# Hybrid decoder block on eight cores: MLP down-projection weights cast inside DRAM ahead of the MLP, squares in eight pieces, and a changed order of two loads

### Which function is being tuned?

```python
hn = rms_norm(h, norm1_g[l])
proj = hn @ w_in[l]                       # q, k, v, u, z
attn = mixture_of_dilations(q, k, v, slopes).reshape(B, S, A)   # 12 heads of 64
gmlp = chunked_spatial_gating(u, z, ...).reshape(B, S, Gw)
mixed = jnp.concatenate([rms_norm(attn, attn_out_g[l]), rms_norm(gmlp, gmlp_out_g[l])], axis=-1)
h = h + mixed @ w_out[l]
hn = rms_norm(h, norm2_g[l])
h = h + jnp.square(jax.nn.relu(hn @ w_ff1[l])) @ w_ff2[l]       # 1024 -> 4096 -> 1024
return rms_norm(h, final_norm_g)
```

### Which lines change?

- All 16 blocks of `w_ff2` are cast by DRAM-to-DRAM transfers of GpSimd's queue into `w2s`, whose rows are now padded to 2112 elements: two blocks in each of passes 8, 9 and 10, four in pass 11, and six in tile 0 (before ff1 groups 8, 12, 16, 20, 24 and 28).
- Tile 0 reads W2b from `w2s` as the other tiles do, and the stores from W2b are gone.
- The squares of the mixed rows (128x4096) are done as eight operations of 128x512.
- The x rows of tile 0 are loaded ahead of the last values (`load_values(11, 2)`) and not behind them.

```diff
--- before.py
+++ after.py
@@ -94,7 +94,7 @@
     ident_d = din("ident", [128, 128])
     out_d = nc.dram_tensor("out", [4096, 1024], F32, kind="ExternalOutput").ap()
     w1s = nc.dram_tensor("w1s", [8, 128, 2, 2112], BF16, kind="Internal").ap()
-    w2s = nc.dram_tensor("w2s", [2, 8, 128, 4, 512], BF16, kind="Internal").ap()
+    w2s = nc.dram_tensor("w2s", [2, 8, 128, 2112], BF16, kind="Internal").ap()
     kh = nc.dram_tensor("kh", [128, 4, 6, 512], BF16, kind="Internal").ap()
     ks = nc.dram_tensor("ks", [6, 128, 2048], BF16, kind="Internal").ap()
     vs = nc.dram_tensor("vs", [6, 6144, 192], BF16, kind="Internal").ap()
@@ -270,7 +270,7 @@
     va_in = [sem("va_in%d" % i) for i in range(3)]
     dn_in, rdn_done, recs_out, rec_in = sem("dn_in"), sem("rdn_done"), sem("recs_out"), sem("rec_in")
     w1s_out = [sem("w1s_out%d" % i) for i in range(8)]
-    w2s_out = [sem("w2s_out%d" % i) for i in range(NW2)]
+    w2s_out = [sem("w2s_out%d" % i) for i in range(16)]
     ks_out = [sem("ks_out%d" % i) for i in range(2)]
     kh_in = [sem("kh_in%d" % i) for i in range(2)]
     fill_mm, pj_done = sem("fill_mm"), sem("pj_done")
@@ -287,7 +287,6 @@
     h1_done, ss2_done, r2_done, hn2_done, hn2T_done = sem("h1_done"), sem("ss2_done"), sem("r2_done"), sem("hn2_done"), sem("hn2T_done")
     W1_in = [sem("W1_in%d" % i) for i in range(NW1 + 2)]
     W2_in = [sem("W2_in%d" % i) for i in range(NW2)]
-    W2c_in = [sem("W2c_in%d" % i) for i in range(NW2)]
     ff1_mm, relu_done, aT_done, ff2_mm, h2_done = sem("ff1_mm"), sem("relu_done"), sem("aT_done"), sem("ff2_mm"), sem("h2_done")
     ssf_done, ssft_done, rf_done, ot_done = sem("ssf_done"), sem("ssft_done"), sem("rf_done"), sem("ot_done")
     out_sem = [sem("out_st%d" % i) for i in range(2)]
@@ -465,12 +464,6 @@
         return old[-1] if old else None
 
     W1_N = {n: 16 * len([m for m in range(n + 1) if w1_buf(m) == w1_buf(n)]) for n in range(64)}
-
-    W2_N = {n: 16 * len([m for m in range(0 if n < 16 else 16, n + 1) if m % NW2 == n % NW2]) for n in range(128)}
-
-    def w2_arrived(eng, n):
-
-        eng.wait_ge((W2c_in if n < 16 else W2_in)[n % NW2], W2_N[n])
 
     def f1_bank(f):
 
@@ -631,7 +624,6 @@
             if P + 1 < 12:
                 load_halo_keys(P + 1)
             if P == 11:
-                load_values(P, 2)
                 break
             if P == 7:
                 sp.wait_ge(att_out, 96)
@@ -664,17 +656,11 @@
         def issue_w2(T, u):
             n = T * 16 + u
             h, g = units2[u]
-            if n < 32:
-                sp.wait_ge(w2s_out[u % NW2], 16 * (u // NW2 + 1))
-                if u < NW2:
-                    sp.wait_ge(w2s_out[(n - NW2) % NW2], 16 * ((n - NW2) // NW2 + 1))
-            sp.wait_ge(ff2_mm, (n - NW2 + 1) * 4)
-            sp.dma_start(out=W2b[n % NW2][:], in_=w2s[h, g]).then_inc(W2_in[n % NW2], 16)
-
-        def store_w2(u):
-            h, g = units2[u]
-            w2_arrived(sp, u)
-            sp.dma_start(out=w2s[h, g], in_=W2b[u % NW2][:]).then_inc(w2s_out[u % NW2], 16)
+            if n < 16:
+                sp.wait_ge(w2s_out[u], 16)
+            if n >= NW2:
+                sp.wait_ge(ff2_mm, (n - NW2 + 1) * 4)
+            sp.dma_start(out=W2b[n % NW2][:].rearrange("p c n -> p (c n)"), in_=w2s[h, g, :, 0:2048]).then_inc(W2_in[n % NW2], 16)
 
         def load_x(T, blk):
             row0 = T * 512 + blk * 128
@@ -691,6 +677,7 @@
         sp.wait_ge(fill_mm, FILL_IX[("pj", 11, 0, 3)] + 1)
         for blk in range(4):
             load_x(0, blk)
+        load_values(11, 2)
         sp.dma_start(out=g2bc[:], in_=g2_d).then_inc(g2_in, 16)
         sp.wait_ge(pv_mm, 264)
         issue_w1(0, 0)
@@ -709,6 +696,8 @@
         issue_w1(0, 6)
         issue_w1(0, 7)
         store_att(11)
+        for u in range(NW2):
+            issue_w2(0, u)
         sp.wait_ge(att_out, 192)
         sp.dma_start(out=gfbc[:], in_=gf_d).then_inc(gf_in, 16)
         for T in range(8):
@@ -722,18 +711,12 @@
             for u in range(NW2 if T else 0):
                 issue_w2(T, u)
             for u in range(NW2, 16):
-                if T == 0:
-                    if u == NW2:
-                        for u0 in range(NW2):
-                            store_w2(u0)
-                    store_w2(u)
-                else:
-                    issue_w2(T, u)
+                issue_w2(T, u)
                 if T < 7 and u < 9:
                     issue_w1(T + 1, u - NW2)
                 if u == 9 and T + 2 < 8:
                     sp.wait_ge(h1_done, (T + 1) * 16)
-                    sp.wait_ge(sq_done, T + 1)
+                    sp.wait_ge(sq_done, 8 * T + 8)
                     sp.dma_start(out=mixT[T % 2][:], in_=mixs[T + 2]).then_inc(mixT_in[T % 2], 16)
         for blk in range(4):
             store_out(7, blk)
@@ -805,21 +788,16 @@
         def cast_w1(i, a):
             gp.dma_start(out=w1s[i, :, a, 0:2048], in_=w_ff1[i, :, 4 * a:4 * a + 4, :].rearrange("p c n -> p (c n)")).then_inc(w1s_out[i], 16)
 
-        def load_w2(u):
-            h, g = units2[u]
-            if u < NW2:
-                if u == 0:
-                    gp.wait_ge(attn_done, 96)
-            else:
-                gp.wait_ge(ff2_mm, (u - NW2 + 1) * 4)
-                gp.wait_ge(w2s_out[u % NW2], 16 * (u // NW2))
-            gp.dma_start(out=W2b[u % NW2][:], in_=w_ff2[h, g]).then_inc(W2c_in[u % NW2], 16)
+        def cast_w2(i):
+            h, g = units2[i]
+            gp.dma_start(out=w2s[h, g, :, 0:2048], in_=w_ff2[h, g].rearrange("p c n -> p (c n)")).then_inc(w2s_out[i], 16)
 
         def square_attn(T):
             gp.wait_ge(mixT_in[T % 2], 16 * (T // 2 + 1))
             if T > 0:
                 gp.wait_ge(fill_mm, FILL_IX[("sm", T - 1, 0, 0)] + 1)
-            gp.tensor_tensor(out=sq[:], in0=mixT[T % 2][:], in1=mixT[T % 2][:], op=ALU.mult).then_inc(sq_done, 1)
+            for c in range(8):
+                gp.tensor_tensor(out=sq[:, c, :], in0=mixT[T % 2][:, c, :], in1=mixT[T % 2][:, c, :], op=ALU.mult).then_inc(sq_done, 1)
 
         def square_relu(T, f):
             n = T * 32 + f
@@ -876,8 +854,16 @@
                 for a in range(2):
                     gp.wait_ge(bias_done, P * 24 + 12 + 4 * a)
                     cast_w1(P, a)
+            if 8 <= P < 11:
+                for a in range(2):
+                    gp.wait_ge(bias_done, P * 24 + 12 + 4 * a)
+                    cast_w2(2 * P - 16 + a)
+            if P == 11:
+                gp.wait_ge(bias_done, 264 + 5)
+                cast_w2(6)
+                cast_w2(7)
             if P == 10:
-                gp.wait_ge(sq_done, 1)
+                gp.wait_ge(sq_done, 8)
             if P >= 1:
                 for e in range(8):
                     scale_attn(P - 1, e // 2, e % 2)
@@ -885,10 +871,14 @@
                 gp.wait_ge(attn_done, 72)
                 square_attn(0)
             if P == 11:
+                cast_w2(8)
+                cast_w2(9)
                 gp.wait_ge(attn_done, 88)
                 square_attn(1)
         for T in range(8):
             for f in range(32):
+                if T == 0 and f >= NF and f % 4 == 0:
+                    cast_w2(8 + f // 4)
                 square_relu(T, f)
                 if (T, f) == (0, NF + 1):
                     fetch_sums(11)
@@ -896,12 +886,6 @@
                     store_reciprocals(11)
                 if (T, f) == (0, NF + 6):
                     broadcast_reciprocals(11)
-                if T == 0 and f == NF + 14:
-                    for u in range(NW2):
-                        load_w2(u)
-            if T == 0:
-                for u in range(NW2, 16):
-                    load_w2(u)
             if T + 2 < 8:
                 square_attn(T + 2)
 
@@ -1005,7 +989,7 @@
                     return
             elif k[0] == "sm":
                 T = k[1]
-                pe.wait_ge(sq_done, T + 1)
+                pe.wait_ge(sq_done, 8 * T + 8)
                 for b in range(4):
                     for c in range(8):
 
@@ -1103,7 +1087,7 @@
         def ff2(T, u):
             n = T * 16 + u
             h, g = units2[u]
-            w2_arrived(pe, n)
+            pe.wait_ge(W2_in[n % NW2], 16 * (n // NW2 + 1))
             if h == 0:
                 pe.wait_ge(aT_done, T * 32 + (g + 1) * 4)
             for blk in range(4):
```

### Where does the old version spend its time?

How to read it: one execution, slowest core, us unless ns; L and a number is a source line. 1 busy time by engine, 2 the same in 40 slices (tenths; PEclk the granted TensorE clock), 3 DMA queues, 4 the chain that set the end, 5 groups by cost and what they waited for, 6 DMA issues and landing times.

```text
span 1850.7 us, 33190 instructions; the slowest of 8 cores (1832.3 to 1850.7 us)
## 1 busy us (share of the span) xinstructions
PE 1708.7 (92%) x11460; PEld 888.2 (48%) x11460; DVE 841.6 (45%) x1122; ACT 771.8 (42%) x1361; POOL 604.6 (33%) x517
## 2 busy tenths in 40 slices
PE   3999999998899888699879999999999999999997
PEld 1565554655555555354334444444444444444443
DVE  3666653989998899645014123032041241230102
ACT  3766754877677786243013123133032132231311
POOL 2122212145534455344124234234143152341330
PEclk8999999999999999899989999999999999999999
DMA  9766647588898865646985553742753465536343
GB/s 217 198 177 170 172 112 196 146 200 217 214 227 224 217 205 164 181 150 139 234 223 189 187 180 112 239 160 86 233 190 131 169 227 154 177 147 206 125 136 114
DMA packets 156753, 330.70 MB, mean 179 GB/s; under 512 B 72800, under 2 KB 90656, under 8 KB 153904
## 3 DMA queue, kind: packets, MB, share of 16 engines
q1 hardware_dynamic: 144176, 283.54, 47.9%
q0 software_dynamic: 12416, 45.03, 13.3%
HBM read 301.44 MB, written 62.59 MB: 197 GB/s over the span
## 4 chain that ended last, share of the span: by engine, by line
PE 74%; DMA 12%; DVE 4%; issue 4%; POOL 3%; ACT 2%; SPq 0%; DVEq 0%; ACTq 0%; POOLq 0%
PE ps L1042 23%; PE ps L1118 21%; PE ps L961 7%; PE ps L1022 6%; PE ps L1003 4%; PE ps L1085 4%; PE ps L936 3%; POOL att L802 3%; DMA rec<-recs 2%; DMA dn<-acc 2%; DMA w2s<-W2b 2%; PE ps L952 2%; PE ps L1066 2%; DMA xt<-x_own 2%; DMA W2b<-w_ff 2%
## 5 line engine op out<-in xcount | busy, mean ns | idle before, releaser
L1118 PE MATMUL ps<-W2b,aT 128*128 128x512 bf16 x2048 | 449.8, 382 | 19.5 <-DMA W2b<-w_ff 19.5
L1042 PE MATMUL ps<-hn2T,W1b 128*128 128x512 bf16 x1984 | 444.4, 382 | 1.7 <-ACT rl L1289 1.7
L829 POOL TENSOR_TENSOR aT<-rl 128x512 bf16<-128x512 f32 x256 | 274.4, 1082 | 456.6 <-ACT rl L1289 456.5
L1253 ACT ACTIVATE P<-ps 128x1024 bf16<-128x1024 f32 x288 | 279.1, 1021 | 133.1 <-PE ps L1066 132.8
L1118 PEld LDWEIGHTS ps<-W2b,aT 128*128 128x128 bf16 x2048 | 201.4, 99 | 266.6 <-issue 29.2
L1042 PEld LDWEIGHTS ps<-hn2T,W1b 128*128 128x128 bf16 x1984 | 194.3, 98 | 236.1 <-issue 13.1
L1523 DVE TENSOR_TENSOR h<-h,ps 128x512 f32<-128x512 f32 x64 | 44.0, 688 | 536.0 <-PE ps L1118 536.0
L1289 ACT ACTIVATE rl<-ps 128x512 f32<-128x512 f32 x256 | 151.5, 597 | 289.5 <-PE ps L1042 249.4
L1478 DVE TENSOR_TENSOR P<-P,wt 128x1024 bf16<-128x1024 bf16 x288 | 244.4, 864 | 36.0 <-ACT P L1253 33.4
L1085 PE MATMUL ps<-P,vaug 128*128 128x128 bf16 (+1 forms) x1920 | 178.3, 232 | 44.3 <-DVE acc L1505 22.6
L1295 ACT ACTIVATE junkc<-h 128x512 bf16<-128x512 f32 x64 | 40.3, 630 | 429.1 <-DVE h L1523 422.0
(11 more groups left out here) (96 smaller groups left out, 1372.8 us busy)
## 6 DMA issues: line engine op xcount, KB each, us to landing
W1b<-w1s SPq DMA_DIRECT2D x62, 1024.0 KB, 9.6
W2b<-w2s SPq DMA_DIRECT2D x112, 512.0 KB, 8.5
vaug<-vs SPq DMA_DIRECT2D x12, 1536.0 KB, 9.8
xt<-x_own SPq DMA_DIRECT2D x32, 512.0 KB, 5.2
h<-x_res SPq DMA_DIRECT2D x32, 512.0 KB, 8.1
out<-ot SPq DMA_DIRECT2D x32, 512.0 KB, 7.1
vs<-vst SPq DMA_DIRECT2D x48, 288.0 KB, 3.0
rec<-recs POOLq DMA_DIRECT2D x24, 512.0 KB, 6.9
```

Of the source, the lines that this page charges most:

```text
L829: gp.tensor_tensor(out=aT[:, f, :], in0=rl[n % 2][:], in1=rl[n % 2][:], op=ALU.mult).then_inc(aT_done, 1)
L1042: m = pe.matmul(ps[:, bk, :], lhsT=W1b[w1_buf(n)][:, c, cc * 128:(cc + 1) * 128], rhs=hn2T[T % 2][:, c, :], start=c == 0, stop=c == 7)
L1118: m = pe.matmul(ps[:, blk, :], lhsT=aT[:, f, blk * 128:(blk + 1) * 128], rhs=W2b[n % NW2][:, cc, :], start=g == 0 and cc == 0, stop=g == 7 ...
L1253: act.activation(out=P2[U % 4][:], in_=ps[:, sA:sA + 2, :], func=AF.Exp).then_inc(exp_done, 1)
```

### How long did it take before?

| | us |
|---|---|
| time, median of 3 runs | 1849.39 (1847.52 to 1851.86) |
| profiled execution: its own time | 1851.73 |
| profiled execution: span of the slowest core | 1850.7 |
| spans of the eight cores | 1832.3 to 1850.7 |
| TensorE busy | 1708.7 (92%) |
| VectorE busy | 841.6 (45%) |
| ScalarE busy | 771.8 (42%) |
| GpSimd busy | 604.6 (33%) |

### What was expected?

The prediction took the kernel to be bound by TensorE nearly everywhere, with the change acting where it is not. Its terms summed as 1849.4 - 26 - 2 + 6 + 2 = 1829 us, range 1821 to 1843.

### What happened to the run time?

The edit saved 1.3% of the run time.

| | us |
|---|---|
| before, median (4 runs) | 1850.62 (1847.52 to 1852.65) |
| after, median (4 runs) | 1831.35 (1825.08 to 1875.09) |
| ratio after to before | 0.9869, 95% interval 0.9835 to 0.9902 |
| profiled execution after: span of the slowest core | 1834.1 (cores 1809.2 to 1834.1) |

The kernel became 1.3% faster, about 24 us by the ratio. The run at 1875.09 is a disturbed one, with a die at a lower clock, and is not part of the ratio; without it the median after is 1827.53.

What follows compares the result with a forecast made beforehand.

Steps and rivals of the forecast that it cites:

- The prediction's term: ff2 of the first MLP tile: with the casts done earlier, tile 0 runs like tile 1, minus 26 us, all on the chain.
- f32 arrival: First MLP tile's second half: second weights arrive as f32 and are stored again before buffer reuse; five waits total 19.5 us.
- 2 us for contention: Attention passes 8 to 11: contention was estimated to add 2 us.
- The queue of the last sums: Last softmax sums, ff1 of tile 0: small transfers share the casts' queue, each hop some us late; 6 us added.
- The feared case: Every hop of the last sums waits for casts, VectorE and TensorE stall, gain eaten: 1855 us; chance of slower 0.05.
- x ahead of the last values: Tile 0's x rows, issued behind 1.5 MB of values, land 10.2 us later; going first may save about 2 us.
- Squares in eight pieces: Squares of the mixed rows, split in eight: same work, no change in time.

### Why was the prediction right?

The prediction gave 1829 us with a range of 1821 to 1843; measured were 1831.35 us, 24 us or 1.3% under the kernel before by the ratio. It had forecast 20 us less, from four terms; the largest was right, the others were smaller than forecast.

**The main cause.** Casting the second MLP weights in DRAM ahead of time takes the f32 reads and the stores out of ff2 of the first MLP tile, and this stage falls from 80.8 to 55.3 us (mean of eight cores). With the casts alone, squares and load order as before, the kernel took 1828.87 us, where the kernel before took about 1854 beside it, ratio 0.9857 (0.9833 to 0.9881), and the stage 55.3 us: the whole gain. The prediction's term was 26 us, measured are 25.5. On core 0, 19.5 of the 26 us are waits and 6.4 are matmuls at the lower clock: the granted clock was 0.89 in the stage before and fell only once the waits had begun; it is 1.00 after.

**Why that stage was slow.** The prediction named f32 arrival, and the store that must land before a buffer is used again, without weighing them. Both count. With the stores left out, but f32 cast on the way into the buffers, the stage took 66.3 us, a block every 4.9 us at a DMA share of 1.03: the f32 reads are worth 11.0 us and the stores with their round trip at least 14.5. With stores put back that no buffer waits for, the matmuls took 72.8 us for 66.4, so the stores' traffic alone costs 6.4. The stage then took 86.7 us and the kernel 1862.69, but 13.9 of the 86.7 are a wait for the next mixed rows, whose load was issued 30 us later behind the stores (930.64 for 900.16 on core 0). How the remaining 8 us divide between the round trip and the traffic stays open. The two are tied together: before, the share of the DMA engines times the stage's length was 75 us of 80.8, and a store that landed in 3.3 us at the quiet end of the stage took up to 31.1 in its middle, where the next block's load waited for it. After the change the engines need 34 us of 55.3.

**Why it was not paid back in attention.** The casts moved into passes 8 to 11, where TensorE waited for other engines and, on core 0, for no DMA. Prediction: 2 us for contention. With the casts alone these passes grew by 1.4 us together, which is about the difference between two profiles of the same work. So 2 us is an upper end, and whether there is a cost at all is not shown.

**The queue of the last sums.** The prediction put 6 us on the small transfers of the last softmax sums standing behind casts in one queue. The mechanism was right, the size too large: the stretch of ff1 of tile 0 in which it shows grew by 3.7 us, from 21.2 to 24.9. From the issue of the fetch to the broadcast's landing took 27.0 us for 23.5, mean of eight cores (30 for 23 on core 0), so TensorE pays about the whole delay. With the two casts issued behind the broadcast it was 23.2 us again, the stretch took 21.3 us and the kernel 1822.93, ratio 0.9829 (0.9804 to 0.9854, which overlaps the interval of the change as a whole, so the stage shows it and the ratio does not). The feared case, about 17 us for a cast at the fetch and as much again behind it, did not come: the fetch took 8.62 us on the chain.

**x ahead of the last values.** Predicted 2 us; it is not shown. Two kernels with whole squares that differ only in this took 72.3 and 73.8 us in pass 11, a difference inside the spread between cores. On core 0 of the change VectorE no longer waited for x (5.3 us before), but it waited 4.1 us for the gain vector of the second norm, which is loaded behind the values.

**Squares in eight pieces.** "Same work, no change" was right as a sum and wrong as a description. GpSimd needs 10.0 us for 7.0, and pass 10 takes 49.4 us for 45.6; pass 11 takes 68.7 for 72.3. The two cancel within 0.2 us, which the prediction had no reason for. That VectorE is no longer shut out during one long square is shown beside the squares of pass 10 (two multiplications in 2.77 us for 7.06), but not as the reason for the shorter pass 11.

### What carries over to other kernels?

Before moving or splitting transfers, multiply the DMA share by the length of the stage. Where that product nearly fills the stage (75 of 80.8 us here), waits for a buffer and waits for bandwidth are hard to tell apart, and taking the transfers out removed both; the same casts cost little in passes where TensorE waited for engines. Put bulk transfers behind the small ones that something waits for when both go through one queue; moving two casts a few issues later was worth 3.6 us of the stretch here. A test that takes a dependence away can move other issues: look at when each load is issued before reading the time as bandwidth. Two effects that cancel look like none, so cut the profile at marks on both sides of an edit before calling it neutral.

### What did the runs show of the hardware?

- A cast costs more than the bytes it writes. By the page of the kernel before, queue 0, which holds all casts, moved 45.03 MB in 13.3% of the span of 16 engines, and queue 1 moved 283.54 MB in 47.9%. An estimate from these rows: 5.5 us of all engines for 1 MB written by queue 0, 3.1 us by queue 1. Queue 0 also holds the small transfers, the broadcasts and loads of attention weights and bias tables, so this is no pure figure of a cast. A closer estimate: the kernel that casts every block twice, once early and once straight into the buffers, moved 53.42 MB by queue 0 in 16.6% of a span of 1835.3 us, so 16 more casts (8.4 MB written) took 59 us more of all engines, 7 us for 1 MB.
- Splitting GpSimd's product of 128x4096 bf16 into eight of 128x512 raised it from 7.0 to 10.0 us beside a busy VectorE, while VectorE's two multiplications beside it fell from 7.06 to 2.77 us.
- With the DMA engines at a share of 1.03, the load of the next mixed rows (1 MB) took 35.0 us from issue to landing, where the same load took 10.2 us at best in that kernel.
